# Two of eight channel tiles of a 31-tap convolution move from VectorE to GpSimd

### Which function is being tuned?

```python
h = rms_norm(x, norm_mix_pre[layer])
proj = h @ w_in[layer]
q, k, v, glu_in, gates = split(proj)
a = dilated_attention(q, k, v, rel_bias)          # 3 groups x 4 heads of 128
c_val, c_gate = split(glu_in, 2)
c = c_val * sigmoid(c_gate)                       # 1024 channels
c = causal_depthwise_conv(c, conv_dw_w, conv_dw_b)  # 31 taps per channel
c = silu(layer_norm(c, conv_ln_g, conv_ln_b))
```

### Which lines change?

Three things change.

1. VectorE does the taps of tiles 0 to 5 only (`V_CONV = 6`), 186 of 248, and all of them in the heads phase, 5 in each slot from slot 0 on. The GLU phase has none, and its turns 1 to 7 become a hardware loop instead of code written out.
2. GpSimd does tiles 6 and 7 in a new function `taps_of`. It has no fused multiply-add there: a tile is one multiplication, then 30 turns of a loop with a multiplication into `tmp` and an addition into `work`, 61 tensor_tensor instructions of 128 x 512, 122 for both tiles. The weight is a column of `vecs` broadcast along the row. Each instruction waits for the one before it. GpSimd starts when VectorE has set `glu_done` at the end of the GLU phase.
3. The slots in which ScalarE finishes a tile become 7, 13, 19 for tiles 0 to 2, 22 for tile 6, 25, 31, 38 for tiles 3 to 5 and 40 for tile 7. `MEAN_AT` stays 43.

```diff
-TAPS_A_GLU = (2, 3)
...
+TAPS_A_SLOT = 5
+V_CONV = 6
+TAPS_TO = [min(TAPS_A_SLOT * _s, TAPS * V_CONV) for _s in range(SLOTS + 1)]
+CONV_AT = {-(-TAPS * (m + 1) // TAPS_A_SLOT): m for m in range(V_CONV)}
+CONV_AT[22], CONV_AT[40] = V_CONV, V_CONV + 1
...
+            def taps_of(m):
+
+                row, product, src = work[:, m % 2 + 2, 0:SEQ], tmp[:, 1, 0:SEQ], cin2[:, m, :]
+                t0 = TAPS * (m - V_CONV)
+                weight = vec("conv_dw_w_2", m).broadcast_to([P, SEQ])
+                if m > V_CONV:
+                    pool.wait_ge(pool_taps, t0)
+                pool.tensor_tensor(row, src[:, 0:SEQ], weight, ALU.mult).then_inc(pool_taps, 1)
+                with pool.Fori(1, TAPS) as t:
+                    weight = vecs[:, ds(t * KD + (VCOL["conv_dw_w_2"] + m), 1)].broadcast_to([P, SEQ])
+                    pool.wait_ge(pool_taps, t + t0)
+                    pool.tensor_tensor(product, src[:, ds(t, SEQ)], weight, ALU.mult).then_inc(pool_products, 1)
+                    pool.wait_ge(pool_products, t + (TAPS - 1) * (m - V_CONV))
+                    pool.tensor_tensor(row, row, product, ALU.add).then_inc(pool_taps, 1)
...
             add_squares_of_res("pre2", SEQ)
+            pool.wait_ge(glu_done, 1)
+            for m in range(V_CONV, KD):
+                taps_of(m)
             add_squares_of_res("pre2f", SEQ)
...
             def conv_out(m):
-                act.wait_ge(taps_done, m + 1)
-                act.activation(cin2[:, m, 0:SEQ], work[:, m % 2, 0:SEQ], ACT.Identity,
+                if m < V_CONV:
+                    act.wait_ge(taps_done, m + 1)
+                else:
+                    act.wait_ge(pool_taps, TAPS * (m + 1 - V_CONV))
+                act.activation(cin2[:, m, 0:SEQ], work[:, m % 2 + 2 * (m >= V_CONV), 0:SEQ], ACT.Identity,
                                bias=vec("conv_dw_b_2", m)).then_inc(conv_ready, 1)
...
                scaled("glu", it * 2 + 1, 1, stage[:, 0, 2:2 + SEQ])
                w_to_lo("glu", it * 2 + 1, 1)
-                if not first:
-                    for n in range(t0 + TAPS_A_GLU[0], t0 + sum(TAPS_A_GLU)):
-                        tap(n)
...
-            for it in range(KD):
-                glu(it, it == 0)
+            glu(0, True)
+            loop(KD, 1, glu, 1)
+            dve.memset(small[:, 6:7], 0.0).then_inc(glu_done, 1)
```

More of the change, by code:

```diff
@@ L96 @@
 BLOCK_AT = [9 * (n // QB + 1) + 2 * (n % QB) + 1 for n in range(HEADS * QB)]
-TAPS_A_GLU = (2, 3)
[L98 to L103, removed]
+TAPS_A_SLOT = 5
[3 more added lines that the diff above has]
+CONV_AT[22], CONV_AT[40] = V_CONV, V_CONV + 1
+CONV_AT = dict(sorted(CONV_AT.items()))
+CONV_NTH = {m: n for n, m in enumerate(CONV_AT.values())}
+assert sorted(CONV_NTH) == list(range(KD)) and list(CONV_NTH)[-1] == KD - 1
+MEAN_AT = max(CONV_AT) + 3
 CENTRED_AT = {MEAN_AT - 1: (0, 1), MEAN_AT: (2, 3, 4), MEAN_AT + 1: (5, 6, 7)}
@@ L262, in two_block_kernel @@
         taps_done = sem("taps_done")
+        pool_taps = sem("pool_taps")
+        pool_products = sem("pool_products")
         conv_ready = sem("conv_ready")
@@ L276, in two_block_kernel @@
         centred = sem("centred")
+        glu_done = sem("glu_done")
         ln_ready = sem("ln_ready")
@@ L1277, in _ @@
             dve.wait_ge(rstd_ready, 3)
[L1279 to L1294, removed]
             def glu(it, first=False):
@@ L1310, in glu @@
                    .then_inc(operand_ready, 1)
-                t0 = (it - 1) * sum(TAPS_A_GLU)
-                if not first:
-                    for n in range(t0, t0 + TAPS_A_GLU[0]):
-                        tap(n)
                 scaled("glu", it * 2 + 1, 1, stage[:, 0, 2:2 + SEQ])
                 w_to_lo("glu", it * 2 + 1, 1)
-                if not first:
-                    for n in range(t0 + TAPS_A_GLU[0], t0 + sum(TAPS_A_GLU)):
-                        tap(n)
                 dve.wait_ge(gate_used, it + (2 + 2 * KD + 1))
@@ L1322, in glu, with tap @@
                 after_step()
-            for it in range(KD):
-                glu(it, it == 0)
+            glu(0, True)
+            loop(KD, 1, glu, 1)
+            dve.memset(small[:, 6:7], 0.0).then_inc(glu_done, 1)
+            def tap(n):
+                m, t = n // TAPS, n % TAPS
+                dst = work[:, m % 2, 0:SEQ]
+                src = cin2[:, m, t:t + SEQ]
+                if t == 0:
+                    if m >= 2:
+                        dve.wait_ge(conv_ready, CONV_NTH[m - 2] + 1)
+                    step(dve.tensor_scalar(dst, src, vec("conv_dw_w_2", m), None, ALU.mult))
+                    return
+                after_step()
+                ins = dve.scalar_tensor_tensor(out=dst, in0=src, scalar=vec("conv_dw_w_2", t * KD + m), in1=dst,
+                                               op0=ALU.mult, op1=ALU.add)
+                if t == TAPS - 1:
+                    ins.then_inc(taps_done, 1)
+                else:
+                    step(ins)
             def biased_scores(n):
@@ L1398, in _ @@
                     m = CONV_AT[n]
-                    dve.wait_ge(conv_ready, m + 1)
+                    dve.wait_ge(conv_ready, CONV_NTH[m] + 1)
                     after_step()
```

### Where does the old version spend its time?

The page is one execution under the profiler, slowest core; times in us unless marked ns, Lnnn a source line. Parts: engine busy times, 40 slices in busy tenths (PEclk is TensorE's granted clock), DMA queues, the critical chain, the costliest instruction groups (busy, mean ns, idle before and its releaser), DMA issues.

```text
span 1711.4 us, 25558 instructions
## 1 busy us (share of the span) xinstructions
PE 1643.0 (96%) x9386; PEld 1430.4 (84%) x9386; DVE 1137.4 (66%) x1551; ACT 558.4 (33%) x719; POOL 69.1 (4%) x69
## 2 busy tenths in 40 slices
PE   7999999799999999889999999999997999999995
PEld 6999999799999988768878888887785788888884
DVE  5334555578888832378899888875555888887324
ACT  4222333332222232342333333557334322222221
POOL 3010000110000000020000000000002000000001
PEclk9999999799999999989999999999997999999998
DMA  4352212122222233212322222222231222222332
GB/s 152 113 163 92 86 58 90 61 74 86 90 93 88 96 98 110 98 49 96 104 86 79 85 86 71 84 74 86 86 98 61 74 98 98 87 97 98 101 108 74
DMA packets 44845, 155.41 MB, mean 91 GB/s; under 512 B 5338, under 2 KB 5850, under 8 KB 44800
## 3 DMA queue, kind: packets, MB, share of 16 engines
q1 hardware_dynamic: 41760, 147.26, 26.0%
q0 software_dynamic: 1312, 4.91, 1.0%
q10 hardware_dynamic: 1728, 2.62, 0.5%
HBM read 152.65 MB, written 6.06 MB: 93 GB/s over the span
## 4 chain that ended last, share of the span: by engine, by line
PE 88%; DVE 8%; ACT 2%; issue 1%; DMA 0%; DVEq 0%; SPq 0%; ACTq 0%
PE ps L398 82%; DVE work L1289 3%; PE ps L625 1%; PE ps L606 1%; DVE res L1034 1%; DVE wlo L977 1%; DVE xl L1005 1%; PE ps L484 1%; PE ps L613 1%; DVE tmp L1029 1%; ACT whi L669 1%; PE ps L568 1%; DMA raw<-w_dram 0%; PE ps L538 0%; ACT cin L886 0%
## 5 line engine op out<-in xcount | busy, mean ns | idle before, releaser
L398 PE MATMUL ps<-xh,whi 128*128 128x258 f32 (+2 forms) x2048 | 585.9, 335 | 27.7 <-DVE xl L1005 16.4
L398 PE MATMUL ps<-xl,whi 128*128 128x258 f32 (+2 forms) x2048 | 577.9, 331 | 0.0
L398 PE MATMUL ps<-xh,wlo 128*128 128x258 f32 (+2 forms) x2048 | 577.1, 330 | 0.0
L669 ACT ACTIVATE whi<-raw 128x1024 fp32r<-128x1024 f32 x272 | 287.9, 1058 | 659.4 <-PE ps L398 658.3
L977 DVE TENSOR_TENSOR wlo<-raw,whi 128x1024 fp32r<-128x1024 f32 x270 | 330.2, 1223 | 226.0 <-ACT whi L669 225.0
L398 PEld LDWEIGHTS ps<-xh,whi 128*128 128x128 f32 x2048 | 348.8, 191 | 72.7 <-issue 22.7
L398 PEld LDWEIGHTS ps<-xl,whi 128*128 128x128 f32 x2048 | 349.0, 191 | 35.5 <-issue 1.0
L398 PEld LDWEIGHTS ps<-xh,wlo 128*128 128x128 f32 x2048 | 348.4, 191 | 36.1
L1289 DVE SCALAR_TENSOR_TENSOR work<-cin,vecs,work 128x512 f32<-128x512 f32 x240 | 180.2, 751 | 6.8
L398 PE MATMUL ps<-fl,whi 128*128 128x512 f32 x352 | 137.0, 389 | 0.0
L398 PE MATMUL ps<-fh,wlo 128*128 128x512 f32 x352 | 136.9, 389 | 0.0
(11 more groups left out here) (180 smaller groups left out, 1600.0 us busy)
## 6 DMA issues: line engine op xcount, KB each, us to landing
raw<-w_dram SPq DMA_DIRECT2D x272, 512.0 KB, 3.3
bias_copies_dram<-bias_rows_dram POOLq DMA_DIRECT2D x12, 320.0 KB, 4.0
res<-x_dram SPq DMA_DIRECT2D x8, 264.0 KB, 7.3
bias<-bias_copies_dram ACTq DMA_DIRECT2D x8, 256.0 KB, 3.0
out_dram<-res SPq DMA_DIRECT2D x8, 256.0 KB, 2.0
dftp<-dftp_dram POOLq DMA_DIRECT2D x1, 550.7 KB, 4.8
bias<-bias_copies_dram ACTq DMA_DIRECT2D x4, 128.0 KB, 2.1
vecs<-vec_dram SPq DMA_DIRECT2D x1, 364.0 KB, 8.4
```

Source lines behind the costliest of these rows:

```text
L398: last = pe.matmul(ps[:, 2 * pair + h, 0:b - a], w[:, slot, cols], xx[:, k, a:b], start=start and n == 0, stop=stop and n == 2)
L669: act.activation(whi[:, slot, :], raw[:, slot, :], ACT.Copy).then_inc(w_hi, 1)
```

### How long did it take before?

| | |
|---|---|
| median of three runs | 1713.85 us |
| the profiled execution: its time | 1713.24 us |
| its span, first to last instruction | 1711.4 us |
| granted TensorE clock, mean | 0.975 |
| TensorE matmuls busy | 96% of the span |
| VectorE busy | 66% |
| ScalarE busy | 33% |
| GpSimd busy | 4% |
| DMA queue of the weights, share of 16 engines | 26% |
| chain of waits, share of the matmul line L398 | 82% |
| GLU phase | about 728 to 835 us |
| heads phase | about 830 to 1190 us |

### What did the forecast say?

TensorE was taken to bound the kernel, with VectorE close behind and made the bound by turns with GpSimd. 47.7 + 49.7 + 1 - 2 = +96 us on 1713.24 gives 1809, with the median's 0.6 1810; range 1776 to 1836.

### What happened to the run time?

Slower: a run takes 4.5% more time than it did.

The changed kernel takes 1792.49 us (median of four runs, 1789.38 to 1793.33) against 1713.97 for the kernel before (also four runs). The ratio is 1.045, with a 95% interval of 1.0436 to 1.0466: 78.5 us slower. The forecast was 1810, in a range of 1776 to 1836.

A forecast was written before the change was run, and what follows sets the result against it.

The forecast's parts named there:

- What bounds, and what relief is worth: GLU and heads phases: TensorE is full, so relief on VectorE gives back at most 0.9 us; GLU taps removed, value 0.
- The mechanism: Heads phase: GpSimd and VectorE instructions reading two SBUF tensors take turns, one each; the next matmul slot needs VectorE's low part.
- The price of a turn: Beside GpSimd, a tap goes from 0.767 to 1.72 us (+0.95), a low part +1.09, a channel sum or normalisation +1.0.
- the 1 us for slot 18: GpSimd's last instruction falls in slot 18 and adds 1 us to the sum.
- the 2 us of lead: VectorE starts about 2 us ahead of TensorE, used up once, so 2 us come off the sum.
- Rival 2: Weaker turns: column multiplications hold VectorE for less, or GpSimd's gaps let two instructions in; +70, 1783 us, chance 0.14.
- signs of being wrong: Taps under 0.9 us, GpSimd's multiplication unlike its addition, its row far beyond slot 18, or 0.43 us matmuls delaying evictions.
- Slots 0 to 8: First nine heads slots: VectorE needs 99.1 us against TensorE's 51.4, extra 47.7; GpSimd does 55 instructions.
- Slots 9 to 17: Heads slots with four attention blocks: VectorE needs 117.6 us against TensorE's 67.9, extra 49.7.
- The lower bound: Only GpSimd's 60 additions take turns: 60 x 0.95 = 57, less VectorE's spare of 13.8 us, is +43.
- Rival 1: Heads phase: idle gaps drop TensorE's clock to 0.50, slowing matmuls and exposing attention hand-overs; +14, 1824 us, chance 0.13.
- Rival 3: Heads phase: no harm, VectorE stays under TensorE's 5.56 us a slot; 1713 us, chance 0.05.

The follow-up runs named there:

- run of tiny fills: Changed kernel with GpSimd's 122 instructions as one-column fills (0.1 us each) and the loop written out, against the kernel before: 1713.7 us, ratio 0.9994.
- The fills: Changed kernel with GpSimd's 122 instructions as 128 x 512 fills that read nothing, loop written out, against the kernel before: 1713.21 us, ratio 0.9996.

### Why was the prediction right, and where it was off?

**What bounds, and what relief is worth.** Held. The run of tiny fills gives ratio 0.9994: the GLU phase's taps, the loop and the 62 taps fewer are worth nothing.

**The mechanism.** Held: turns of one instruction each between the two engines, from GpSimd's first to its last instruction, TensorE waiting for the low part, full again behind it. The fills show that it is the reading. Two kinds of VectorE instruction were assumed to run free, the scores' (one operand in PSUM, L1335, now L1355), for which the earlier trace rows stood, and the reduce (L1340, now L1360), which had no row. Beside the attention block of slot 16 VectorE's rows are

```profile
1006.45 1.61 DVE L1355 SCALAR_TENSOR_TENSOR probs<-ps,bias 128x256 f32<-128x256 f32 x3
1008.09 1.49 DVE L1360 TENSOR_REDUCE small<-probs 128x1 f32<-128x1280 f32 x1
...
1012.25 1.70 DVE L1369 TENSOR_SCALAR probs<-probs,small 128x1280 f32<-128x1280 f32 x1
```

and GpSimd works beside them:

```profile
1007.76 1.04 POOL L380 TENSOR_TENSOR tmp<-cin,vecs 128x512 f32 x1 [0.28 <-POOL work L382]
1008.88 1.28 POOL L382 TENSOR_TENSOR work<-work,tmp 128x512 f32<-128x512 f32 x1
```

The three of L1355 take 1.61 us together and the reduce of 128 x 1280 takes 1.49, to the hundredth what they took without GpSimd. The Trainium skill (SBUF — State Buffer, Who interferes with whom) says that a reduce never contends, and the trace agrees. GpSimd's two instructions ran at their 1.04 and 1.28 us there. The division L1369 took 1.70 us instead of 0.89, though it reads only one tensor and a column, and so did the first tap of a tile (L1337, 0.48 alone) with up to 1.26. So the theory's "two operands from SBUF" is too narrow. The prediction had priced the division, but gave no reason for it.

**The price of a turn: the term that was off.** The forecast put a tap at 1.72 us (+0.95), a low part at +1.09 and a division at +1.0. VectorE by line over slots 0 to 17:

```profile
L1340 DVE SCALAR_TENSOR_TENSOR work<-cin,vecs,work 128x512 f32<-128x512 f32 x90 | 136.0, 1511 | 2.6
L1003 DVE TENSOR_TENSOR wlo<-raw,whi 128x1024 fp32r<-128x1024 f32 x18 | 38.9, 2159 | 0.9 <-ACT whi L692 0.9
L1369 DVE TENSOR_SCALAR probs<-probs,small 128x384 f32<-128x384 f32 (+3 forms) x4 | 5.3, 1313 | 0.1
```

A tap is at 1.51 us, +0.76 over the 0.751 of the same kind of row before. A low part is at 2.16 (+0.94 over 1.22) and a division at 1.31 (+0.64). All prices together add 91 us to VectorE's work instead of the 111 of the sum: 70 instead of 86 for the taps, 17 instead of 20 for the low parts, 2.5 instead of 4 for the divisions. Less VectorE's spare of 14 us that is 77, and the shift is 76.6. So the count of instructions and the spare were right, and neither the 1 us for slot 18 nor the 2 us of lead shows.

The prices came from the earlier trace rows, in which GpSimd reads two full rows (1.28 us alone, by the runs), and were used for instructions of which half read a row and a column (1.04 alone). That step failed. It is worth 1799.6 - 1792.5 = 7.1 us of the 17.5 between forecast and result. The other 10.4 stand even with two full rows throughout. There the turn is 1.69 us, as in the earlier trace rows, but a tap is only 0.88 us longer than alone, since the 1.755 of the earlier trace rows (528 columns) had pulled the value up to 1.72. Besides, a tap that meets only the tail of a GpSimd instruction waits for no more than the tail, which is argued, not measured apart.

**Rival 2 and the signs.** Rival 2, with a chance of 0.14, had named this cause. Its +70 is 8.5 us from the measured +78.5, the forecast's +96 is 17.5 away, and 1792.49 lies just below the forecast's own range of 1793 to 1820. By size rival 2 was the nearer. The wide range holds the result because it took in the upper half of rival 2. One of the signs of being wrong did come: GpSimd's multiplication lasted clearly less than its addition, 1.26 against 1.64 us. TensorE's busy time wasn't about half in the first nine slots either, but 64.24 of 90 us, as its matmuls ran at a lower clock there.

**By slots.** Slots 0 to 8 were to take VectorE 99.1 us and took 94.5 (from the low part at 839.06 to the one at 933.60). Slots 9 to 17 were to take 117.6 and took 102.2 (to 1035.77). The split isn't quite fair: the first stretch holds 48 taps instead of 45, because taps ahead of an attention block come before the low part. Over both, 93 taps stand against 90, and 196.7 us against 216.7. In the second stretch the taps were a little cheaper too (1.48 us), and the attention work of 14.5 us was somewhat high. GpSimd ended at 1033.3 instead of 1050, just ahead of the low part that opens slot 18.

**Bounds and gap.** The lower bound, which let the multiplications by a column hold VectorE for nothing, was too far down: columns alone cost 62 us. That GpSimd's own gap costs nothing held, by the written-out loop. The lead of 2 us, for which the prediction named no row, is not seen in any run.

**Rival 1, the clock.** It did fall, to 0.90 and 0.84 in the two stretches. VectorE waited 0.9 us in all for ScalarE's high parts over slots 0 to 17, so the slower matmuls stayed behind VectorE's 10 us a slot and cost nothing that shows. **Rival 3** fell with the first row of the timeline.

What stays open is why VectorE's part of a turn is 0.41 to 0.46 us where a tap alone lasts 0.75. The runs show turns, not what happens within one.

### What carries over to other kernels?

Before work goes to GpSimd, look what VectorE does at that time. Each GpSimd multiplication or addition beside a VectorE that is near its limit and reads two SBUF operands costs the kernel some 0.64 to 0.81 us here (128 x 512 in float32), so 61 instructions to replace 31 taps is a loss even for VectorE: 62 taps of 0.77 us were taken off it (48 us) and 91 us of waiting put on it (196.7 us from the first low part at 839.06 to the one at 1035.77, against the free 45.5 + 60.0). 51 of the same instructions cost 0.9 us in all where VectorE had 40 us of 90 to spare. And where TensorE is busy for 222 of 223 us, no relief of another engine can pay, however cheap.

To price such a move, take the duration of the helper's instruction from a row where nothing holds it up. A duration from a crowded stretch has the wait in it already, as the copy's 1.12 us had.

### What did the runs show of the hardware that was not expected?

- A VectorE tap beside GpSimd gets longer by GpSimd's duration alone less a constant of 0.36 to 0.40 us, over three kinds of instruction: a copy of 128 x 512 (0.61 us alone, +0.25), a multiplication by a column (1.04, +0.68), two full rows (1.28, +0.88).
- A broadcast column as second operand is cheaper for both sides than a full row: a turn of 1.49 us against 1.69.
- GpSimd's fills, 0.53 us each, cost VectorE's taps nothing (751 ns with and without).
- A VectorE instruction with one tensor operand can be held up too: the division of 128 x 1280 by a column took 1.70 us beside GpSimd and 0.89 without. A reduce over as many was not: 1.49 us both times.
